# Gate-projection weights asked for block by block, with their high parts on another engine

## The diff under test

- The four raw weight blocks of a unit are each asked for when the low part that read their place last is made (after low parts 1, 3, 4 and 6 of the unit before), where all four waited for all seven low parts. GpSimd's sums still wait for all four blocks and all seven low parts.
- The high parts are cast by ScalarE, after all sums, where GpSimd cast them. Low parts of the next unit are made from the third product of a unit on (two at the third, two at the fourth, then one each), where they began at the fourth with four.
- One token block of the second pass stays in SBUF, so that two kept blocks (four loads) come back between the passes where three did. The places of the other blocks and the order of their loads change with it.
- In the combine stage w_out takes the place of w_a_out and w_b_out and the other way round, their pieces are asked for in another order, and the first four column blocks need three pieces where they needed four.

```diff
@@ -152,10 +152,11 @@
-    REGIONS = (((K1, 0), (0, 2), (K2, 0), (0, 3), (1, 2), (1, 3), (K2, 1)),
-               ((K1, 0), (1, 1), (K2, 0), (0, 2), (0, 3), (1, 2), (1, 3)))
+    REGIONS = (((K1, 0), (0, 2), (K2, 0), (0, 3), (1, 3), (1, 1), (K2, 1)),
+               ((K1, 2), (1, 0), (K2, 2), (0, 0), (0, 3), (1, 3), (1, 1)))
     MADE = {1: T2, 3: T3, 4: T1, 5: T4}
-    KEPT = {0: (K1, 2), 2: (K2, 2), 6: (K2, 3)}
+    KEPT = {2: (K2, 2), 6: (K2, 3)}
+    READY_AT = {2: (0, 1), 3: (2, 3), 4: (4,), 5: (5,), 6: (6,)}
@@ -349,7 +350,7 @@
-        m = combine(nc, scope, {**v, "wH": cH, "wL": cL, "w_raw": c_raw, "sem": sem_later, "gates_saw": (dve_saw, SUMS * GS)})
+        m = combine(nc, scope, {**v, "wH": cH, "wL": cL, "w_raw": c_raw, "sem": sem_later, "gates_saw": (dve_saw, SUMS * (GS - 1) + SAW[5])})
@@ -389,9 +390,9 @@
                     f = s % GP
-                    if s:
-                        sp.wait_ge(g_lo, NP * s)
                     for i, (c0, kh) in enumerate(((CGA, K1), (CGA, K2), (CGB, K1), (CGB, K2))):
+                        if s:
+                            sp.wait_ge(g_lo, NP * (s - 1) + (1, 3, 4, 6)[i])
@@ -430,13 +431,14 @@
                 sp.wait_ge(proj_done, after(Z0 + ZN // 2 - 1))
-                for i in sorted(MADE):
+                for i in (1, 3, 4):
                 sp.wait_ge(proj_done, after(Z0 + ZN - 1))
+                install(0, 5)
@@ -460,11 +462,9 @@
                             sp.dma_start(scn[:, :], snew_dram.rearrange("b h g -> (b h) g")).then_inc(snew_moved, 16)
-                        if s == GP - 3:
-                            install(1, 1)
                         if s == GP - 1:
-                            for i, freed in ((0, 0), (3, 1), (2, 2), (4, 3), (5, 4), (6, 5)):
-                                sp.wait_ge(g_done, NP * s + freed + 1)
+                            for i in range(1, NP):
+                                sp.wait_ge(g_done, NP * s + i)
@@ -489,12 +489,13 @@
                             branch_inputs(0)
-                            for i in range(4):
-                                sp.wait_ge(g_stored[i], 16 * GP)
-                            gates(0, range(4))
-                            for n in range(1, NP + 1):
-                                sp.wait_ge(g_done, NP * s + n)
+                            for n, freed in enumerate((0, 2, 4, 5, 1, 3, 6), 1):
+                                sp.wait_ge(g_done, NP * s + freed + 1)
                                 load_weights(n)
+                                if n == 2:
+                                    for i in range(4):
+                                        sp.wait_ge(g_stored[i], 16 * GP)
+                                    gates(0, range(4))
@@ -556,13 +557,6 @@
                     nc.gpsimd.tensor_tensor(w4[:, 6, :, :], w4[:, 1, :, :], w4[:, 5, :, :], ALU.subtract).then_inc(g_sum, 1)
-                    pool.wait_ge(g_sum, 4 * s + 4)
-                def weight_hi(s, i):
-                    if s:
-                        pool.wait_ge(g_done, NP * (s - 1) + i + 1)
-                    nc.gpsimd.tensor_copy(aH[:, i, :, :], raw_of(i)).then_inc(g_hi, 1)
@@ -575,8 +569,6 @@
                     weight_sums(s)
-                    for i in range(NP):
-                        weight_hi(s, i)
@@ -713,11 +705,10 @@
-                token_lo(0, 1)
+                for i in (1, 3, 4):
+                    token_lo(0, i)
                     weight_lo(0, i)
-                for i in (3, 4, 5):
-                    token_lo(0, i)
@@ -735,10 +726,16 @@
                                                         AX.X, ALU.add).then_inc(snew_ready, 1)
-                            if s == GP - 2 and i == 3:
+                            for n in READY_AT.get(i, ()) if s + 1 < GS else ():
+                                weight_lo(s + 1, n)
+                            if s == 0 and i == 2:
+                                token_lo(0, 5)
+                            if s == GP - 1 and i == 3:
                                 token_lo(1, 1)
-                            if s == GP and i < 3:
-                                token_lo(1, 3 + i)
+                            if s == GP - 1 and i == 5:
+                                token_lo(1, 3)
+                            if s == GP and i in (0, 2):
+                                token_lo(1, 4 + i // 2)
@@ -785,28 +782,24 @@
                                 dve.wait_ge(aTs_ready, 1)
-                            if s == GS - 2 and i in (0, 2):
-                                n = i // 2
+                            if s == GS - 2 and i in (0, 5):
+                                n = i // 5
                                 if i == 1:
-                                    pooling_lo()
-                                if i == 2:
+                                    dve.wait_ge(g_lo, NP * GS)
                                     gate_a(0)
+                                if i == 2:
+                                    pooling_lo()
                                     attention_lo()
+                                if i == 5:
                                     weights_lo(2)
-                                if i == 5:
-                                    weights_lo(3)
-                            if s + 1 < GS and i >= 3:
-                                for n in range(0 if i == 3 else i, i + 1):
-                                    weight_lo(s + 1, n)
@@ -841,6 +834,13 @@
+                def weight_hi(s, i):
+                    act.wait_ge(g_sum, 4 * s + 4)
+                    if s:
+                        act.wait_ge(g_done, NP * (s - 1) + i + 1)
+                    nc.scalar.activation(aH[:, i, :, :], raw_of(i), ACT.Copy).then_inc(g_hi, 1)
@@ -848,8 +848,11 @@
                     za_silu(q)
-                    if 7 <= q < 7 + len(MADE):
-                        token_hi(0, sorted(MADE)[q - 7])
+                    if 7 <= q < 10:
+                        token_hi(0, (1, 3, 4)[q - 7])
+                    if q >= 10:
+                        for i in range(4) if q == 10 else range(4, NP):
+                            weight_hi(0, i)
@@ -882,15 +885,17 @@
                         for i in range(NP):
+                            for n in READY_AT.get(i, ()) if s + 1 < GS else ():
+                                weight_hi(s + 1, n)
                             after_product(s, i)
-                            if s == GP - 2 and i == 1:
+                            if s == 0 and i == 1:
+                                token_hi(0, 5)
+                            if s == GP - 1 and i == 3:
                                 token_hi(1, 1)
-                            if s == GP - 1 and i == 4:
+                            if s == GP - 1 and i == 5:
                                 token_hi(1, 3)
-                            if s == GP - 1 and i == 6:
-                                token_hi(1, 4)
-                            if s == GP and i == 0:
-                                token_hi(1, 5)
+                            if s == GP and i < 2:
+                                token_hi(1, 4 + i)
@@ -900,15 +905,16 @@
                                 nc.scalar.activation(a_odd, psA[QUAD:QUAD + NS, :], ACT.Copy).then_inc(odd_read, 1)
-                            if s == GS - 2 and i in (0, 2):
-                                group_exp(i // 2)
+                            if s == GS - 2 and i in (0, 5):
+                                group_exp(i // 5)
                             if s == GS - 1:
-                                if i == 1:
+                                if i == 2:
                                     pooling_hi()
-                                if 2 <= i < 5:
-                                    weights_hi(i - 1)
+                                if i == 3:
+                                    weights_hi(1)
                                     attention_hi()
+                                    weights_hi(2)
@@ -996,7 +1002,7 @@
                             pe.wait_ge(t_lo, made_count(p, i))
-                        elif p:
+                        elif p and i in KEPT:
@@ -1031,8 +1037,8 @@
                                 last.then_inc(turned, 1)
-                            if s == GS - 1 and i in (1, 4):
-                                transposes(i // 4)
+                            if s == GS - 1 and i in (1, 3):
+                                transposes(i // 3)
@@ -2055,10 +2061,10 @@
         QW, HK = TT // 4, KT // 2
-        W_O = 2 * QW
-        pieces = ((0, 1), (1, 0), (1, 1), (0, 0), (0, 2), (0, 3), (1, 2), (1, 3))
-        BRANCH_PIECES, OUT_PIECES = 4, (7, 8)
-        LATE_HI, LATE_LO = {1: 4, 3: 5, 4: 6, 5: 7}, {1: 4, 3: 5, 5: 6, KT - 1: 7}
+        W_O, W_AB = 0, 2 * QW
+        pieces = ((0, 1), (1, 2), (0, 2), (0, 3), (1, 3), (1, 0), (0, 0), (1, 1))
+        BRANCH_PIECES, OUT_PIECES = (3, 5), (7, 8)
+        LATE_HI, LATE_LO = {0: 3, 1: 4, 2: 5, 4: 6, 6: 7}, {0: 3, 2: 4, 4: 5, 6: 6, KT - 1: 7}
@@ -2107,7 +2113,7 @@
```

(6 more changed lines are left out.)

## The computation

```python
h = rms_norm(x, norm_g) * (1 + scale) + shift          # 2048 prompt tokens + 8 samples, D = 1024
q, k, v, z_a, u_b, z_b, g_a, g_b = split(h @ w_in)      # g_a, g_b: 1024 columns each
a = dilated_attention(q, k, v)                          # samples read their carried keys and values
p = pool_mix(u_b)
ya = (a * silu(z_a)) @ w_a_out
yb = (p * silu(z_b)) @ w_b_out
m = sigmoid(g_a) * ya + sigmoid(g_b) * yb
y = x + gate * (m @ w_out)
```

## Where the time went without the edit

| what | value |
|---|---|
| time, median of 3 (lowest to highest) | 2214.98 us (2214.28 to 2215.87) |
| profiled execution, its time / its span | 2218.7 us / 2216.9 us |
| mean granted TensorE clock | 0.981 |
| TensorE matmul busy | 2097.0 us (95%) |
| VectorE busy | 1084.0 us (49%) |
| ScalarE busy | 624.2 us (28%) |
| GpSimd busy | 522.2 us (24%) |
| matmuls of the gate stage | 1397 to 1826 us of the span |

### Its profile

One profiled execution on the slowest core, in us unless ns is written; L12 is line 12 of the kernel. 1 busy time (PEld: TensorE's weight loads), 2 busy tenths in 40 slices (PEclk: granted clock), 3 DMA queues, 4 the chain that ended last, 5 costly groups with the idle time before them and its releaser, 6 DMA issues.

```text
span 2216.9 us, 38614 instructions
## 1 busy us (share of the span) xinstructions
PE 2097.0 (95%) x13575; PEld 1992.0 (90%) x13575; DVE 1084.0 (49%) x2627; ACT 624.2 (28%) x2166; POOL 522.2 (24%) x629
## 2 busy tenths in 40 slices
PE   5999999999999999999999999988878978999999
PEld 3889999999999999999989999988867877999887
DVE  3543333334434434444323454756548757666664
ACT  4633333333333333333451111211121132111010
POOL 2222111111112111121107454444434420000000
PEclk9999999999999999999999999999989999999999
DMA  9655666664654655544427665757855475454342
GB/s 345 243 180 188 219 203 194 200 206 152 193 183 162 193 165 172 173 162 126 118 62 238 197 206 185 207 157 182 241 168 138 107 215 187 163 174 143 133 138 60
DMA packets 295036, 392.18 MB, mean 177 GB/s; under 512 B 26276, under 2 KB 251892, under 8 KB 293453
## 3 DMA queue, kind: packets, MB, share of 16 engines
q1 hardware_dynamic: 240057, 347.69, 50.1%
q10 hardware_dynamic: 54812, 42.33, 6.6%
HBM read 279.65 MB, written 198.50 MB: 216 GB/s over the span
## 4 chain that ended last, share of the span: by engine, by line
PE 75%; DVE 8%; DMA 6%; POOL 4%; SPq 3%; issue 2%; ACT 1%; ACTq 0%; DVEq 0%; POOLq 0%
PE a_pp L1074 12%; PE a_pp L1072 12%; PE a_pp L1073 12%; DMA w<-in_w_in_dram 4%; PE pp L1072 3%; PE pp L1074 3%; PE pp L1073 3%; PE c_py L1072 3%; PE c_pa L1073 3%; PE c_py L1073 3%; PE c_py L1074 3%; PE c_pa L1072 2%; PE c_pa L1074 2%; DVE aL L682 2%; PE po L1913 2%
## 5 line engine op out<-in xcount | busy, mean ns | idle before, releaser
L1072 PE MATMUL a_pp<-a_wH,hH 128*128 128x384 f32 x1520 | 527.8, 347 | 5.7 <-DVE qkv L1714 5.2
L1074 PE MATMUL a_pp<-a_wH,hL 128*128 128x384 f32 x1520 | 515.4, 339 | 0.0
L1073 PE MATMUL a_pp<-a_wL,hH 128*128 128x384 f32 x1520 | 513.6, 338 | 0.0
L1500 POOL TENSOR_TENSOR a_rs<-a_ms,a_mhalf 128x2 f32<-128x2 f32 (+1 forms) x204 | 140.5, 689 | 839.4 <-DVE a_ms L1703 839.4
L1072 PE MATMUL g_bank<-hH,aH 128*128 128x258 f32 x896 | 267.4, 298 | 55.1 <-DVE sums L709 43.6
L1072 PEld LDWEIGHTS a_pp<-a_wH,hH 128*128 128x128 f32 x1520 | 286.6, 189 | 9.7 <-ACT qkv L1598 4.4
L1703 DVE TENSOR_SCALAR a_ms<-a_ss 128x2 f32<-128x2 f32 (+1 forms) x204 | 34.5, 169 | 522.7 <-ACT a_junk L1592 522.5
L1073 PEld LDWEIGHTS a_pp<-a_wL,hH 128*128 128x128 f32 x1520 | 286.7, 189 | 0.0
L1074 PEld LDWEIGHTS a_pp<-a_wH,hL 128*128 128x128 f32 x1520 | 285.9, 188 | 0.0
L1073 PE MATMUL g_bank<-hL,aH 128*128 128x258 f32 x896 | 263.7, 294 | 0.0
L1074 PE MATMUL g_bank<-hH,aL 128*128 128x258 f32 x896 | 263.2, 294 | 0.0
(11 more groups left out here) (290 smaller groups left out, 4050.0 us busy)
## 6 DMA issues: line engine op xcount, KB each, us to landing
out_dram<-in_state_kv_w_dram SPq DMA_DIRECT2D x64, 1023.5 KB, 5.6
qkv_dram<-qkv SPq DMA_DIRECT2D x192, 192.0 KB, 2.1
qkv_in<-qkv_dram SPq DMA_DIRECT2D x192, 192.0 KB, 2.6
a_wst<-in_w_in_dram SPq DMA_DIRECT2D x38, 512.0 KB, 7.2
gl<-gT_dram SPq DMA_DIRECT2D x64, 264.0 KB, 4.0
gT_dram<-out ACTq DMA_DIRECT2D x64, 257.0 KB, 5.9
w<-in_w_in_dram SPq DMA_DIRECT2D x64, 256.0 KB, 7.1
out_dram<-in_state_kv_w_dram SPq DMA_DIRECT2D x8, 2044.0 KB, 12.6
```

What stands on the lines that cost most here:

```text
L1072: nc.tensor.matmul(out, sH, mH, start=(i == 0), stop=False)
L1073: nc.tensor.matmul(out, sH, mL, start=False, stop=False)
L1074: last = nc.tensor.matmul(out, sL, mH, start=False, stop=(i == len(terms) - 1))
L1500: nc.gpsimd.tensor_tensor(rs[0:rows, s % 2, :], ms[0:rows, s % 2, :], mhalf[0:rows, :], ALU.pow).then_inc(powered, 1)
```

## Timing with the edit

The kernel takes 2192.20 us (median of 4, 2191.6 to 2192.99) where the one before, run beside it, takes 2214.63 us: a ratio of 0.99, with a 95% interval of 0.9883 to 0.9917, or 22.4 us (1.0%) less. The forecast was 47 us less; the time lies inside the stated range of 2146 to 2194 us, at its slow end. The profiled execution takes 2191.6 us with a span of 2189.4 us; the spans differ by 27.5 us, since the profiled execution of before (2218.7 us) lies 4 us above its median.

The account below looks back on a forecast made before the run. The prediction took the gate stage's ring of load, sums, high and low parts to bound TensorE. Ordinary units 39 us, change of passes 3 and combine 5 sum to 47 us, so 2168 us, range 2146 to 2194.

Parts of the forecast that it names:

- the ring: Gate stage: load, sums, high and low parts, next ask hold TensorE, costing about 4 us a unit; afterwards 20 to 22 us.
- ordinary units: Gate stage: units run at about 21.5 us, 3 us less each over some 13 units, 39 us.
- change of passes: DMA is full there; two loads fewer give perhaps 3 us, since the next weights queue behind the installs.
- combine stage: Of the 8.6 us that TensorE waits ahead of the combine, about 5 us should go.
- the way to end slower: VectorE, waiting at the third product, holds back PSUM additions; units take 25.2 us, kernel about 2226 us; slower given 0.04.

## Looking back

### Why the prediction was wrong

The units of the gate stage are counted from 0 to 15; the change of passes lies between units 7 and 8, and the step to a unit runs from the first product of the unit before to its own. The change made the kernel 22.4 us faster (2214.63 to 2192.20 us), less than half of the forecast 47 us. The direction was right, and so was the ring (weights land, GpSimd's sums, high and low parts, the next ask) as what held the ordinary units. The terms for the change of passes and for the combine stage had the wrong sign, and the start of the stage was put at nothing. The spans of the two profiled executions differ by 27.5 us, and by them the sum compares like this (us gained):

| term | forecast | measured |
|---|---|---|
| ordinary units | 39 | 42.4 |
| change of passes (unit 7 to unit 10) | 3 | -5.7 |
| start of the stage (to unit 1) | none | -6.2 |
| step to unit 15 | none | -2.0 |
| combine stage, to the end | 5 | -2.8 |
| unit 15 itself, and an earlier start | none | 1.8 |

**The main cause of the outcome.** Asking for each weight block as its place comes free takes the load out of the ring, ScalarE's casts shorten the rest of it, and the ordinary units run at TensorE's pace. In the traces ten ordinary units (from unit 1 to unit 7 and from unit 10 to unit 14) went from 257.3 to 214.9 us, 42.4 us less. Some 17 us of that are lost at four places where the units are not ordinary. With all four blocks asked for late again, and nothing else undone, the kernel took 2245.4 us; with the low parts put back to the fourth product as well it took 2211.77 us, 0.44% under the kernel before. With the early ask kept, but GpSimd casting again, it took 2207.08 us, 0.4% under the kernel before. The whole change gives 1.0%, so for the whole kernel the early ask with the earlier low parts and the casts on ScalarE are worth about the same. In the ten units the ask weighs more: taking it and the earlier low parts away costs 29.6 us there, taking ScalarE's casts away 10.7 us. At the start of the stage and at the change of passes the early ask with the earlier low parts loses 11.3 us. An early ask with the low parts at the fourth product in every unit was not run, so the two are not told apart.

**The ordinary units: right, with some luck.** The forecast was 21.5 us a unit, 3 us less each, 39 us over some 13 units. The ten units took 21.5 us on average: six of them 20.3 us each (121.9 us), the pace of the matmuls alone, with TensorE's idle time down from 21.2 to 0.65 us, and the four later ones 23.25 us. But they came from 25.7 us, where the forecast read 24.5 us from three rounds of the ring, and they are ten and not 13; the two errors nearly cancel. With GpSimd casting a low part took VectorE 874 ns on average in units 1 to 7, with ScalarE casting 687 ns. The Trainium skill's page "SBUF — State Buffer", section "SBUF: two separate sides", says that a GpSimd operation that reads SBUF and a VectorE operation with two inputs there take one port pair in turns, one blocking the other. The two means agree with that, and no run here separates it from other causes.

**The change of passes: the step that failed.** The forecast gave it 3 us, for two loads fewer while DMA is full, and put VectorE's wait for the next unit's weights at nothing there: it named that wait only as a way for all units to end slower. The loads were not what failed. The step to unit 8, in which the installs lie, fell from 35.8 to 29.3 us, although only one load fewer stands there: eight where nine did, because a block that was loaded two units earlier before the change now comes with the others. But the steps to units 9 and 10 grew from 28.7 to 32.9 and from 24.4 to 32.5 us, and from unit 7 to unit 10 5.7 us were lost (88.9 to 94.6 us). Two programs that run in order did it. SyncE first: the blocks of unit 9, for which the first place is free when VectorE has made the first low part of unit 8, stood behind six installs. SyncE's queue after (start, duration, what, count):

```profile
1573.04 3.80 SPq L404 DMA_DIRECT2D hL<-kept_dram  x1
1576.88 14.69 SPq L396 DMA_DIRECT2D w<-in_w_in_dram  x4
...
1617.46 0.33 SPq L476 DMA_DIRECT2D pnew_dram<-pcn  x1
1621.66 0.29 SPq L478 DMA_DIRECT2D pn<-pnew_dram  x1
1622.00 24.01 SPq L396 DMA_DIRECT2D w<-in_w_in_dram  x8
```

The first block of unit 9 is asked for at 1576.88 us, after the last install, and all four have landed only at 1596.8 us. The first of unit 10 could have been asked for from 1603 us on, and stands behind the round trip of the samples' weights until 1622.00 us. That order is not new: the kernel before asks for the same blocks behind the same installs and the same round trip, and the early ask brings these weights no sooner to the unit that waits for them. GpSimd's sums for unit 9 begin 12.3 us after the first product of unit 8, where they began 11.1 us after it, and those for unit 10 begin 10.4 us after that of unit 9, where it was 8.4 us. SyncE's queue before:

```profile
1607.29 11.36 SPq L395 DMA_DIRECT2D w<-in_w_in_dram  x4
...
1642.84 0.28 SPq L478 DMA_DIRECT2D pn<-pnew_dram  x1
1643.17 24.80 SPq L395 DMA_DIRECT2D w<-in_w_in_dram  x8
```

What is new is VectorE's order. In unit 8, after (start, duration, line, operation, count, idle before it and what ended that):

```profile
1589.82 0.69 DVE L694 TENSOR_TENSOR out<-g_bank,sums 128x516 f32<-128x516 f32 x1
1602.69 1.29 DVE L674 TENSOR_TENSOR aL<-w,aH 128x512 fp32r<-128x512 f32 x2 [12.18 <-ACT aH L842]
1603.90 2.29 DVE L679 TENSOR_TENSOR hL<-m_raw,hH 128x2056 fp32r<-128x2056 f32 x1
```

The same unit before:

```profile
1618.33 2.29 DVE L687 TENSOR_TENSOR hL<-m_raw,hH 128x2056 fp32r<-128x2056 f32 x1
1620.54 0.69 DVE L705 TENSOR_TENSOR sums<-g_bank,sums 128x516 f32<-128x516 f32 x1
1631.23 4.11 DVE L682 TENSOR_TENSOR aL<-w,aH 128x512 fp32r<-128x512 f32 x4 [10.00 <-POOL aH L565]
```

After the change VectorE stands idle for 12.18 us at the next unit's low parts, whose weights are not there, with the token block's low part (hL) behind them that TensorE needs in this unit: TensorE waits 13.2 us. The block's high part was ready at 1588.8 us. In unit 9 the samples' weighted values stand behind the low parts in the same way, and TensorE waits 9.0 us for them. Before, the token block came first, and TensorE's longest wait there was 8.1 us. With the asks moved ahead in SyncE's program the kernel took 2177.95 us and this stretch 82.1 us; with the low parts of units 0, 8 and 9 one product later it took 2183.1 us and the stretch 85.6 us, 3.3 us less than before the change and so near the forecast's 3 us; with both, 2175.11 us and 82.0 us. So the loss needs both, weights that come late and VectorE's wait for them ahead of what TensorE needs now, and each edit alone turns it into a gain. The transfers themselves were not the limit: with the same bytes asked for in another order the stretch is 12.5 us shorter.

**Unit 0: left out of the forecast.** The chain after (start, duration, what):

```profile
1405.43 7.54 DMA w<-in_w_in_dram
...
1416.94 1.27 POOL w L559
1418.23 0.64 ACT aH L842
1418.90 0.56 DVE aL L674
1419.51 0.68 DVE aL L674
1420.19 2.22 DVE hL L679
1422.55 0.55 PE g_bank L1078
```

Unit 0's sixth product waits 11.7 us for a token block whose low part comes right behind two low parts of unit 1, and these wait for a load, the sums and a cast; before the change this block's low part was made ahead of the stage. The stretch to unit 1 grew by 6.2 us, from 30.9 to 37.1 us. With the low parts of units 0, 8 and 9 one product later it fell back to 31.3 us. This is the mechanism that the forecast named as the way to end slower, VectorE held at the third product by weights that land late. It was judged for the ordinary units, where it hardly acts; it acts at the seams. The Trainium skill's page "TensorE: Matmul & The Clock Gate", section "Architectural detail: the array is 16× 32×32, not 1× 128×128", says that VectorE works its queue strictly in order. The trace agrees, since the token's high part was done at 1404.7 us and its low part began at 1420.2 us, directly behind the two others.

**Ahead of unit 15.** The weights of unit 15 stood behind SyncE's wait for the samples' result, as they did before the change, and the step to it grew from 30.2 to 32.2 us; with the asks moved ahead it was 28.6 us.

**The combine stage: won, then given back.** The forecast was 5 us of the 8.6 us that TensorE waited at its start. That wait fell to 2.2 us, but the next one is 8.2 us, in front of the fifth column block, and the first product with w_out starts 38.8 us after the stage's end, where it started 34.1 us after it. The chain after (start, duration, what):

```profile
1799.26 9.23 DMA gT_dram<-out
1808.78 0.70 DVE gm L2268
...
1817.03 2.29 DVE m_wL L2304
1819.44 0.58 PE c_pa L1078
```

VectorE's program waits for the last store of the gates to land, at 1808.5 us, before its first multiplication (gm) of the combine stage, and the low parts of the late weight pieces come behind that multiplication. TensorE could start sooner, but that multiplication hardly did: it began 12.8 us after the stage's last product, where it began 14.6 us after it before the change. This is read from the traces; no run undid the combine stage's order by itself, so that this is the cause of the lost 2.8 us is not shown.

### What to carry to other kernels

When a load is asked for earlier, walk the program of the engine that asks and of every engine that consumes, and look at the units that are not like the others: what stands ahead of the new ask there, and what now stands behind a wait that used to be short. An early consumer pays only where its data come early: where the weights came late, low parts at the third product held TensorE for 11.7 and 13.2 us, and putting them one product later in three units of 16 took about 9 us off the kernel. Sum a forecast by stretches, seams as their own terms, and let a mechanism that you name as the risk act where its condition is met, not on the average unit.

### What the runs showed of the hardware that was not expected

With the waits, lost clock went too: from unit 1 to unit 7 about the same matmuls (1010 and 1011 in the traces) were busy 129.31 us at a mean granted clock of 0.93 before, and 121.25 us at 1.00 after, 8.1 us that were no idle time. A mean of 0.93 lies between the two levels, 1.2 and 2.4 GHz; the mean was lowest in the stretch with the longest waits, 0.86 at the change of passes after.

Issuing was dear behind the installs: there four weight asks kept SyncE busy from 1576.88 to 1591.57 us, 2.4 to 4.2 us each, where the median of all 64 is 0.38 us and four in a row took 3.33 us at the start of the stage, from 1403.46 us. The DMA share was about full in both stretches, 1.01 and 1.10, so a busy DMA alone does not explain it; what does was not tested.
